# Dealing a backbone's dependent steps into separate gaps of its expert gathers, and moving half a search one tile on

## The chip, the cores and the metric

The kernel runs on one core of one Trainium2 chip, in float32. The metric is device microseconds of one execution. One launch computes the whole step.

## The reference, cut to what matters

Two trunk layers act on a prompt of 128 tokens and, apart from it, on 256 sample tokens that read cached context. A layer is: modulated RMSNorm, one input projection, four mixers beside each other (gated convolution, latent attention, bidirectional retention, pooling), an output projection with gated residual; then RMSNorm and a product-key expert retrieval. The retrieval decides the time:

```python
q = (xt @ w_q).reshape(T, PEER_HEADS, 2, PEER_HALF)
s = jnp.einsum('thpd,hpnd->thpn', q, subkeys)
s1, i1 = lax.top_k(s[:, :, 0], PEER_TOPK)          # 8 heads, 16 of 128 keys, twice
s2, i2 = lax.top_k(s[:, :, 1], PEER_TOPK)
cand = (s1[..., :, None] + s2[..., None, :]).reshape(T, PEER_HEADS, PEER_TOPK * PEER_TOPK)
top_s, sel = lax.top_k(cand, PEER_TOPK)
eidx = jnp.take_along_axis(cidx, sel, axis=-1)
gates = jax.nn.softmax(top_s.astype(jnp.float32), axis=-1)
a = jnp.einsum('td,thkd->thk', xb, u_tab[eb])       # 128 rows of 1024 for each token
coef = gb.astype(xb.dtype) * jax.nn.gelu(a)
y = jnp.einsum('thk,thkd->td', coef, v_tab[eb])     # and 128 more
```

## The kernel before, in words

The work is cut into six tiles of 128 tokens, in the order 0 (prompt, layer 0), 1 and 2 (sample, layer 0), 3 (prompt, layer 1), 4 and 5 (sample, layer 1). `m` numbers the four blocks that go through the mixers together: tile 0; tiles 1 and 2; tile 3; tiles 4 and 5.

**Gathers.** Each tile has 128 picks. For each, GpSimd's queue issues one indirect DMA for the u row of all 128 tokens (512 KB) and one for the v row; u of pick n is followed by v of pick n - 4. There are 8 u buffers (`U_SLOTS`) and 7 v buffers (`V_SLOTS`), so the queue stops when the next u buffer hasn't been read by its dot (line 2203, VectorE) or the next v buffer hasn't been added (TensorE, line 1290, with a diagonal of coefficients that ScalarE builds, line 1688; or VectorE, line 2196). The picks are taken in groups of four, 32 groups to a tile (`NG`). At a group VectorE does four dots, adds the v rows of the group before that are its own, and multiplies coefficients (line 2208); TensorE adds the rest one position later.

**Gaps.** Before each group of tile t lies a gap, in which the engines do pieces of the work that the next tiles need. The pieces are called beats: a stage such as `("mla", 1)` is written as a generator in each engine's program, and beat i is what lies between two of its yields. One list, `schedule()`, gives the order of beats and groups; every engine walks through it in that order and does its part of each beat. So in one gap a beat whose PE part waits for a DVE part of the beat ahead of it holds up both engines' queues. Semaphores keep it right in any order of the gaps.

The stages: `ln` (norm; beat 0 VectorE, 1 transposes, 2 the token-major copy), `in` (projection: `zm`, `wide`, `rvg` are products with a weight block, `turn` transposes), `mla`, `ret`, `conv`, `pool` (mixers), `out` (beat 0 gate, then one product for each half and tile), `q` (query), `score`, `topk` (a half search of four heads in 19 beats, on VectorE; three parts in tile 0), `gatey`, `finish`. Tile 0's list holds the search's rest, projection, mixers, output and query of tiles 1 and 2 and half the search of tile 1; tile 1's the other half, all of tile 2's search and layer 1's modulation; tile 2's the projection, mixers, query of tile 3 and both halves of tile 3's search; tile 3's those of tiles 4 and 5 and half the search of tile 4; tile 4's the rest.

**Dealing.** `along(t, work)` deals a tile's list, in order, into gaps 1 to 29 of its 32. `loads` gives each beat a planned time on PE and on DVE; `shares` gives the planned time of a gap with its group, for the best number n of v rows on VectorE:

```python
ROW_US, ADD_US, DOTS_US = 2.1, 1.3, 5.4
PACE_US = 9.6
return min((max(PACE_US, pe + ROW_US * (G - n), dve + DOTS_US + ADD_US * n), n) for n in range(G))
```

A gap takes beats until this exceeds the level, and the level is the lowest, in steps of 0.1, at which all of the list fits. `VECTOR_SHARE` keeps n for each group. A level is thus a planned time of the fullest gaps; before the change it is 14.3 for tile 0, 11.5 for tile 1, 13.8 for tile 2, 12.9 for tile 3 and 10.7 for tile 4. A half search is planned as 33.9 us of VectorE.

**Weights.** SP's queue loads w_mod, w_in, w_out and peer_w_q in blocks of 2 MB, in quarters, through a ring of six quarters (`wring`); a quarter is loaded when the one that held its place has been used.

Of the kernel before, what the change touches and what calls it, by code (L numbers as in the profile page):

```python
# [341 lines left out]
def mixers(m):  # L342

    one = "mla ret mla ret mla ret mla ret mla ret ret mla ret conv mla mla ret mla pool ret mla pool"
    two = "mla ret mla ret mla mla ret mla ret mla mla ret mla mla mla mla conv mla ret mla pool mla ret mla ret mla pool mla ret mla"
    return woven(one if len(TILES[m]) == 1 else two, {"mla": ("mla", m), "conv": ("conv", m), "ret": ("ret", m), "pool": ("pool", m)})

def queries(m):

    ts = TILES[m]
    if len(ts) == 1:
        got = woven("out out out ln ln", {"out": ("out", m), "ln": ("ln", 2, ts[0])})
# [35 lines left out]
def schedule():
# [15 lines left out]
    def plain(stages):  # L405

        return [beat for _, beat in beats_of(stages)]

    def along(t, work):

        work = [(loads(stage)[i], (stage, i)) for stage, i in work]

        def deal(level):

            gaps, left = [[] for _ in range(NG)], list(work)
            for i in range(1, NG - TAIL):
                pe = dve = 0.0
                while left:
                    p, v = left[0][0]
                    if gaps[i] and shares(pe + p, dve + v)[0] > level:  # L420
                        break
                    pe, dve = pe + p, dve + v
                    gaps[i].append(left.pop(0)[1])
            return None if left else gaps

        level = shares(0.0, 0.0)[0]
        while deal(level) is None:
            level += 0.1
        got = []
        for i, gap in enumerate(deal(level)):  # L430
            got += gap + [("groups", t, i, i + 1)]
        return got

    ln_0 = [beat for _, beat in beats_of([("ln", 1, 0)])]
    order = [beat for _, beat in beats_of([("start", 0)] + mod_stages(0, range(2)))] + ln_0[:1]
# [4 lines left out]
    for k, beat in enumerate(project_0[IN_FIRST:]):  # L440
        n = len(project_0) - IN_FIRST
# [6 lines left out]
    for g, n in (1, IN_SECOND), (2, IN_THIRD):  # L448
# [3 lines left out]
        for k in range(n):  # L452
# [2 lines left out]
    order += along(0, late + mixers(1) + queries(1) + search(1, 1, 1) + plain([("gatey", 0)]))  # L455
    order += along(1, plain([("finish", 0)] + choose(1)[2:] + choose(2) + mod_stages(1, range(1, 12))
                            + [("modscale", 1, 1), ("modscale", 1, 2), ("keys", 1), ("decay", 1), ("gatey", 1)]))
    order += along(2, plain([("finish", 1), ("ln", 1, 4), ("ln", 1, 3), ("in", 2)]) + mixers(2) + queries(2) + search(2, 3, 2)
                   + plain([("gatey", 2)]))
    order += along(3, plain([("finish", 2), ("ln", 1, 5), ("in", 3)]) + mixers(3) + queries(3) + search(3, 4, 1) + plain([("gatey", 3)]))  # L460
    order += along(4, plain([("finish", 3)] + choose(4)[2:] + choose(5) + [("gatey", 4)]))
    order += along(5, plain([("finish", 4), ("gatey", 5)]))
    order += [beat for _, beat in beats_of([("finish", 5)])]
# [1907 lines left out]
```

How the kernel before makes its waits and increments, by code:

```python
        @block.sync  # L842
# [5 lines left out]
            def weight(n):  # L848
                what, layer, cc, last = BLOCKS[n]
                rows = a[what][layer].rearrange("(k p) n -> p k n", p=P)
                for j in range(QUARTERS):
                    q = QUARTERS * n + j
                    if held_by[q] is not None:
                        m, k = divmod(held_by[q], QUARTERS)
                        if k < QUARTERS - 1:
                            sp.wait_ge(w_used, (QUARTERS - 1) * m + k + 1)
                        else:
                            key = BLOCKS[m][3]
                            sp.wait_ge(bank_filled[slot(*key)], use(*key))
                    off = 0
                    for c0, w in cc:
                        sp.dma_start(quarter_home(q)[:, :, off:off + w], rows[:, 2 * j:2 * j + 2, c0:c0 + w])\
                          .then_inc(w_landed[slot_of[q]], 16)
                        off += w
# [14 lines left out]
            for stage, i, *_ in ORDER:  # L880
                if stage == "groups" or i:
                    continue
                if stage == ("keys", 1):
                    sp.wait_ge(picked_ready, nth("picked", (2, 1)))
                    sp.wait_ge(mixed_ready, nth("mixed", TILES[1][-1]))
                    layer_constants(1)
                if stage == ("finish", 3):
                    sp.wait_ge(y_conv_ready, nth("y_conv", 3))
                    sp.dma_start(normf, a["norm_f"].partition_broadcast(P)).then_inc(normf_landed, 16)
```

## Time and profile before

| | us |
|---|---|
| median of 3 runs | 2504.9 |
| lowest and highest | 2500.81, 2513.5 |
| the profiled execution | 2511.5 |
| its span on the core | 2509.7 |
| first coef multiply (line 2208), last | 193.2, 2492.4 |
| busy: PE, DVE, ACT, POOL | 1908.9, 1689.6, 559.7, 1523.5 |
| moved by the DMA engines | 939.90 MB |

The span is the time from the first to the last instruction that the profile shows. A group's place in the trace is read from the start of its coef multiply: 193.2 is group 0 of tile 0, and 628.5, 1027.6, 1428.4, 1844.3 and 2177.4 are group 0 of tiles 1 to 5. The interval between two of them is a gap with its group. The DMA share of a stretch is the mean busy share of the core's 16 DMA engines as the profile counts it, which goes slightly above 1 where their packets overlap.

### The profile page before, as it was taken

What the parts mean: (1) busy time and instruction counts of PE and PEld (TensorE: products, weight loads), DVE (VectorE), ACT (ScalarE), POOL (GpSimd) and SP (SyncE); (2) the same over time, 40 slices, a digit from 0 to 9 for tenths busy, and PEclk for the clock granted to TensorE, in tenths of its full rate; (3) what the DMA queues carried; (4) which work ended last, traced back from release to release, by engine and by line L of the source; (5) the groups of instructions that cost most, each with busy time, mean ns of one, the idle gap of its engine ahead of it and who ended that gap; (6) DMA issues with size and microseconds to landing.
All of it is one profiled execution on the core that took longest, in us unless ns stands there. A gap on an engine that the chain in (4) does not pass through costs nothing.

```text
span 2509.7 us, 19519 instructions
## 1 busy us (share of the span) xinstructions
PE 1908.9 (76%) x5234; PEld 843.7 (34%) x5234; DVE 1689.6 (67%) x3772; ACT 559.7 (22%) x1378; POOL 1523.5 (61%) x1562
## 2 busy tenths in 40 slices
PE   7888987777777667686777778687777777777776
PEld 3443444343322122333333334345333222222222
DVE  0348785867999546657779658685978885555444
ACT  2431233211221002212312212412222211111111
POOL 2015665656777345566756756575777777677774
PEclk9889987889999777897888898898899999999999
DMA  9949997999999999899999999799999999999997
GB/s 338 388 154 385 400 344 275 367 347 370 409 409 409 399 378 387 344 399 408 367 407 380 391 397 378 274 375 344 374 407 409 409 409 409 401 410 410 409 409 300
DMA packets 299043, 939.90 MB, mean 375 GB/s; under 512 B 33764, under 2 KB 47432, under 8 KB 298936
## 3 DMA queue, kind: packets, MB, share of 16 engines
q0 software_dynamic: 222496, 809.28, 82.8%
q1 hardware_dynamic: 74376, 127.39, 14.0%
q10 hardware_dynamic: 2064, 2.00, 0.2%
q8 instruction: 44, 0.72, 0.1%
q14 instruction: 63, 0.52, 0.1%
HBM read 936.55 MB, written 2.00 MB: 374 GB/s over the span
## 4 chain that ended last, share of the span: by engine, by line
DVE 28%; DMA 27%; PE 18%; POOL 11%; issue 8%; ACT 4%; SPq 0%; DVEq 0%; ACTq 0%; POOLq 0%
DVE ubuf L2203 13%; DMA vbuf<-in_peer_v_dram,eidx 12%; DMA ubuf<-in_peer_u_dram,eidx 7%; PE ysum L1290 6%; POOL ubuf L2260 6%; POOL vbuf L2260 5%; DMA wring<-in_w_mod_dram 4%; DMA wring<-in_w_in_dram 3%; PE bank L990 3%; DVE acc L2196 3%; PE bank L1252 2%; PE bank L1213 1%; PE bank L1232 1%; PE bank L929 1%; DVE scratch L2076 1%
## 5 line engine op out<-in xcount | busy, mean ns | idle before, releaser
L1290 PE MATMUL ysum<-vbuf,diag 128*128 128x512 f32 x2364 | 1206.5, 648 | 343.6 <-DMA vbuf<-in_peer_v_dram,eidx 200.4
L2203 DVE CUSTOM_DVE_ANT_0 ubuf<-ubuf,h_bank 128x1024 f32<-128x1024 f32 x768 | 906.8, 1218 | 287.9 <-DMA ubuf<-in_peer_u_dram,eidx 275.4
L2260 POOL DMA_INDIRECT vbuf<-in_peer_v_dram,eidx x768 | 764.3, 995 | 516.4 <-PE ysum L1290 303.4
L2260 POOL DMA_INDIRECT ubuf<-in_peer_u_dram,eidx x768 | 745.9, 971 | 418.2 <-issue 201.5
L1290 PEld LDWEIGHTS ysum<-vbuf,diag 128*128 128x128 f32 x2364 | 448.5, 203 | 1056.7 <-issue 550.9
L1677 ACT ACTIVATE act_dot<-dot 128x4 f32<-128x4 f32 x192 | 39.4, 205 | 1139.6 <-DVE dot L2203 1137.2
L2196 DVE SCALAR_TENSOR_TENSOR acc<-vbuf,coef,acc 128x1024 f32<-128x1024 f32 x171 | 219.4, 1283 | 67.3 <-DMA vbuf<-in_peer_v_dram,eidx 56.4
L1688 ACT ACTIVATE diag<-ident,coef 128x128 f32<-128x128 f32 x591 | 202.6, 393 | 226.8 <-DVE coef L2208 164.7
L990 PE MATMUL bank<-wring,hT 128*128 128x512 f32 (+1 forms) x424 | 193.0, 606 | 31.0 <-DMA wring<-in_w_in_dram 23.3
L990 PEld LDWEIGHTS bank<-wring,hT 128*128 128x128 f32 x424 | 82.5, 199 | 133.8 <-issue 89.8
L2208 DVE TENSOR_TENSOR coef<-act_dot,gates 128x4 f32<-128x4 f32 x192 | 31.2, 162 | 100.4 <-ACT act_dot L1677 100.4
L929 PE MATMUL bank<-wring,cond 128*32 128x512 f32 x224 | 62.4, 792 | 43.9 <-DMA wring<-in_w_mod_dram 43.9
L1213 PE MATMUL bank<-wring,hT 128*128 128x512 f32 x184 | 81.1, 593 | 0.5 <-DMA wring<-in_w_out_dram 0.5
L1252 PE MATMUL bank<-hT,wring 128*128 128x256 f32 x256 | 62.8, 406 | 18.7 <-ACTq L1419 10.2
L2072 DVE MAX8 scratch<-scratch 128x8 f32<-128x128 f32 (+1 forms) x144 | 36.8, 323 | 53.7 <-ACTq L1651 53.0
L2203 DVE DVE_READ_ACCUMULATOR2_ANT dot<- 128x1 f32 x768 | 63.1, 82 | 0.0
L1252 PEld LDWEIGHTS bank<-hT,wring 128*128 128x128 f32 x256 | 51.9, 205 | 30.6 <-ACTq L1419 10.6
L1786 DVE TENSOR_TENSOR modc<-bank,cols 128x8 f32<-128x8 f32 x21 | 3.5, 167 | 85.9 <-PE bank L942 85.9
L1677 ACT ACT_TABLE_LOAD x40 | 51.3, 1283 | 23.2 <-DVE dot L2203 17.7
L1213 PEld LDWEIGHTS bank<-wring,hT 128*128 128x128 f32 x184 | 34.9, 191 | 44.5 <-issue 43.1
L2074 DVE FIND_INDEX8 scratch<-scratch 128x8 uint32<-128x128 f32 (+1 forms) x144 | 44.6, 330 | 0.0
L2080 DVE FIND_INDEX8 scratch<-scratch 128x8 uint32<-128x128 f32 (+1 forms) x144 | 44.6, 329 | 0.0
(300 smaller groups left out, 1312.4 us busy)
## 6 DMA issues: line engine op xcount, KB each, us to landing
wring<-in_w_mod_dram SPq DMA_DIRECT2D x60, 512.0 KB, 14.2
wring<-in_w_in_dram SPq DMA_DIRECT2D x40, 512.0 KB, 13.1
wring<-in_w_out_dram SPq DMA_DIRECT2D x30, 512.0 KB, 11.7
wring<-in_peer_w_q_dram SPq DMA_DIRECT2D x26, 512.0 KB, 10.6
ubuf<-in_peer_u_dram,eidx POOLq DMA_INDIRECT x768, 9.9
vbuf<-in_peer_v_dram,eidx POOLq DMA_INDIRECT x768, 10.1
ubuf<-in_w_mod_dram SPq DMA_DIRECT2D x22, 512.0 KB, 11.6
vbuf<-in_w_mod_dram SPq DMA_DIRECT2D x14, 512.0 KB, 11.5
```

The source lines that it names most:

```text
L929: mm = pe.matmul(ps[g:g + 32, :], cond[:, 2 * k:2 * k + 32], quarter(n, k, slice(0, 512)), start=(k < 4), stop=(k >= 4))
L990: mm = pe.matmul(ps[:, 0:width], hT[:, k, span([t])], quarter(n, k, slice(0, width)), start=(k == 0), stop=(k == DC - 1))
L1213: mm = pe.matmul(ps[:, :], yT[:, k, cc], quarter(n, k, slice(0, 512)), start=(k == 0), stop=(k == DC - 1))
L1252: mm = pe.matmul(ps[:, 0:T], quarter(n, k, slice(P * i, P * i + P)), hT[:, k, span(TILES[m])], start=(k == 0), stop=(k == DC - 1))
L1290: mm = pe.matmul(ysum[:, b, :], diag[:, (n - 1) % DIAGS, :], vbuf[:, pick % V_SLOTS, 512 * b:512 * b + 512], start=first and r == rows[0], ...
L1677: act.activation(act_dot[:, :], dot[:, :], ACT.Gelu_apprx_tanh).then_inc(gelu_done, 1)
L1688: act.activation(diag[:, (n - 1) % DIAGS, :], ident[:, :], ACT.Copy, scale=coef[:, i % 2, r:r + 1]).then_inc(diag_built, 1)
L2074: each(lambda k: dve.max_index(idx[k][:, 0:8], vals[k][:, 0:8], src[k]))
L2080: each(lambda k: dve.max_index(idx[k][:, 8:16], vals[k][:, 8:16], src[k]))
L2196: dve.scalar_tensor_tensor(out=acc[:, :], in0=vbuf[:, n % V_SLOTS, :], scalar=coef[:, i % 2, r:r + 1], in1=acc[:, :], op0=ALU.mult, op1=AL ...
L2203: dve.tensor_tensor_reduce(ubuf[:, n % U_SLOTS, :], ubuf[:, n % U_SLOTS, :], h2_bank[:, :, :].rearrange("p b n -> p (b n)"), 1.0, 0.0, ALU ...
L2260: pool.indirect_dma_start(buf[:, n % slots, :], None, rows, bass.IndirectOffsetOnAxis(eidx[:, t % 2, p:p + 1], 0))\
```

## The change

Three things, in the planner alone. `needs(beat)` names for a beat the beats whose result it needs soon after they are issued, and `along` closes a gap when the next beat needs one that the gap already holds. `beside_search` weaves a half search between the eight projection beats of tile 5. And tile 3's second half search (the prompt tile of layer 1) leaves tile 2's list (`search(2, 3, 2)` becomes `search(2, 3, 1)`) and is woven into tile 3's projection. Conditions that end in `and False` do nothing.

```diff
--- before.py
+++ after.py
@@ -382,8 +382,64 @@
     return got[:4] + rows_of(m) + got[4:]
 
 
+def beside_search(m, t, g):
+
+    project = [(("in", m), i) for i in range(len(beats(("in", m))))]
+    picking = [(("topk", t, g), i) for i in range(len(beats(("topk", t, g))))]
+    got, n = [], len(project)
+    for k, beat in enumerate(project):
+        got += [beat] + picking[len(picking) * k // n:len(picking) * (k + 1) // n]
+    return got
+
+
 def choose(t):
     return [("score", t), ("topk", t, 0), ("topk", t, 1)]
+
+
+def needs(beat):
+
+    stage, i = beat
+    kind, *a = stage
+    before = [(stage, i - 1)]
+    if kind == "ln":
+        which, t = a
+        m = M_OF[t]
+        if i == 0 and which == 2 and False:
+            return [(("out", m), len(TILES[m]) + 1 + TILES[m].index(t))]
+        return before
+    if kind in ("ret", "pool", "finish"):
+        return before
+    if kind == "modcol" and False:
+        return [(("modrow", *a), 0)]
+    if kind == "out" and i == 1:
+        return [((name, *a), len(beats((name, *a))) - 1) for name in ("mla", "ret", "pool", "conv")]
+    if kind == "q":
+        if len(TILES[a[0]]) == 1 and i >= 2:
+            return [(stage, i - 2)]
+        return [(("ln", 2, t), 1) for t in TILES[a[0]]] if i == 0 else []
+    if kind == "score":
+        return [(("q", M_OF[a[0]]), len(beats(("q", M_OF[a[0]]))) - 1)]
+    if kind == "topk" and i == 0:
+        return [(("score", a[0]), len(beats(("score", a[0]))) - 1)]
+    if kind == "in":
+        key = projection(a[0])[i]
+        if key[0] == "turn":
+            return [(stage, projection(a[0]).index(("wide", *key[1:])))]
+        return [(("ln", 1, t), 1) for t in PROJ[a[0]]] if i == 0 else []
+    if kind != "mla":
+        return []
+    m = a[0]
+    nt, n = len(TILES[m]), 0
+    got = []
+    if nt <= i < 2 * nt:
+        got = [i - nt]
+    elif 2 * nt <= i < 4 * nt:
+        got = [i - 1] if i % 2 else [(i - 2 * nt) // 2 + nt, i - 1]
+    elif i < 4 * nt + 2 and i >= 4 * nt:
+        got = list(range(nt, 2 * nt))
+    elif i >= 4 * nt + 2:
+        got = [i - 1] + ([4 * nt, 4 * nt + 1] if (i - 4 * nt - 2) % 4 == 0 else [])
+    return [(stage, j) for j in got]
 
 
 def schedule():
@@ -416,8 +472,10 @@
             for i in range(1, NG - TAIL):
                 pe = dve = 0.0
                 while left:
-                    p, v = left[0][0]
+                    (p, v), beat = left[0]
                     if gaps[i] and shares(pe + p, dve + v)[0] > level:
+                        break
+                    if any(other in needs(beat) for other in gaps[i]):
                         break
                     pe, dve = pe + p, dve + v
                     gaps[i].append(left.pop(0)[1])
@@ -455,9 +513,9 @@
     order += along(0, late + mixers(1) + queries(1) + search(1, 1, 1) + plain([("gatey", 0)]))
     order += along(1, plain([("finish", 0)] + choose(1)[2:] + choose(2) + mod_stages(1, range(1, 12))
                             + [("modscale", 1, 1), ("modscale", 1, 2), ("keys", 1), ("decay", 1), ("gatey", 1)]))
-    order += along(2, plain([("finish", 1), ("ln", 1, 4), ("ln", 1, 3), ("in", 2)]) + mixers(2) + queries(2) + search(2, 3, 2)
+    order += along(2, plain([("finish", 1), ("ln", 1, 4), ("ln", 1, 3), ("in", 2)]) + mixers(2) + queries(2) + search(2, 3, 1)
                    + plain([("gatey", 2)]))
-    order += along(3, plain([("finish", 2), ("ln", 1, 5), ("in", 3)]) + mixers(3) + queries(3) + search(3, 4, 1) + plain([("gatey", 3)]))
+    order += along(3, plain([("finish", 2), ("ln", 1, 5)]) + beside_search(3, 3, 1) + mixers(3) + queries(3) + search(3, 4, 1) + plain([("gatey", 3)]))
     order += along(4, plain([("finish", 3)] + choose(4)[2:] + choose(5) + [("gatey", 4)]))
     order += along(5, plain([("finish", 4), ("gatey", 5)]))
     order += [beat for _, beat in beats_of([("finish", 5)])]
```

## Rows read from the trace of the kernel before

**Rows 1.** The page: DMA busy in tenths in 40 slices, all packets, GpSimd's queue.
```profile
DMA  9949997999999999899999999799999999999997
...
DMA packets 299043, 939.90 MB, mean 375 GB/s; under 512 B 33764, under 2 KB 47432, under 8 KB 298936
...
q0 software_dynamic: 222496, 809.28, 82.8%
```

**Rows 2.** By stretch: length; busy PE, PEld, DVE, ACT, POOL; PE clock, DMA share, GB/s.
```profile
193.20:323.10 129.90, 112.71 (x279) 50.19 (x277) 102.55 (x264) 31.41 (x65) 75.47 (x78) 0.95 1.02 393
323.10:450.60 127.50, 102.32 (x376) 56.92 (x376) 93.31 (x189) 41.59 (x97) 72.90 (x72) 0.85 0.84 306
450.60:542.30 91.70, 65.68 (x252) 44.26 (x252) 59.99 (x95) 20.73 (x47) 52.84 (x49) 0.87 0.95 356
542.30:628.50 86.20, 61.29 (x132) 25.88 (x132) 69.03 (x182) 17.41 (x46) 60.40 (x64) 0.90 0.98 369
628.50:1027.60 399.10, 286.13 (x728) 102.68 (x728) 285.76 (x693) 66.64 (x176) 249.22 (x258) 0.85 1.02 399
1027.60:1070.50 42.90, 32.82 (x87) 16.76 (x88) 29.62 (x47) 15.89 (x34) 19.73 (x20) 0.85 0.83 312
1070.50:1201.00 130.50, 101.41 (x251) 46.82 (x249) 93.12 (x152) 28.75 (x67) 85.88 (x83) 0.83 1.03 404
1201.00:1285.60 84.60, 60.83 (x202) 30.43 (x202) 57.82 (x95) 22.15 (x50) 51.27 (x50) 0.86 0.99 376
1285.60:1428.40 142.80, 105.89 (x220) 44.52 (x220) 119.58 (x340) 27.37 (x74) 101.37 (x105) 0.87 1.00 388
1428.40:1529.50 101.10, 77.37 (x183) 34.45 (x183) 64.86 (x120) 23.69 (x51) 56.21 (x57) 0.86 1.04 401
1529.50:1663.90 134.40, 104.65 (x368) 55.85 (x368) 98.76 (x182) 39.99 (x95) 79.90 (x80) 0.87 0.86 318
1663.90:1763.00 99.10, 72.06 (x252) 46.91 (x252) 67.38 (x106) 21.75 (x50) 60.59 (x57) 0.85 0.93 354
1763.00:1844.30 81.30, 62.81 (x148) 27.61 (x148) 66.55 (x180) 17.87 (x48) 60.05 (x64) 0.92 1.01 396
1844.30:2177.40 333.10, 253.82 (x552) 92.11 (x552) 251.66 (x643) 64.16 (x177) 248.17 (x258) 0.98 1.03 408
2177.40:2492.40 315.00, 245.16 (x505) 86.94 (x506) 163.98 (x291) 51.50 (x157) 226.00 (x241) 0.98 1.02 407
```

**Rows 3.** The same view: tile 2's search gaps, one of them, and two bare groups.
```profile
1305.50:1388.60 83.10, 60.62 (x128) 25.94 (x128) 79.45 (x227) 16.02 (x41) 56.28 (x57) 0.85 0.98 379
1316.90:1330.00 13.10, 7.10 (x16) 2.96 (x16) 12.49 (x28) 4.30 (x8) 7.70 (x9) 0.88 1.03 410
1388.60:1393.70 5.10, 4.37 (x5) 1.83 (x6) 4.80 (x9) 1.48 (x5) 3.75 (x4) 0.50 0.93 324
1400.80:1411.00 10.20, 10.20 (x25) 4.56 (x24) 5.06 (x10) 1.81 (x5) 7.70 (x9) 1.00 1.03 411
```

**Rows 4.** The same view: a pair of gaps of tile 3, and two single ones.
```profile
1554.60:1574.30 19.70, 15.58 (x66) 8.42 (x66) 18.82 (x36) 4.42 (x11) 14.21 (x15) 1.00 1.03 409
1605.10:1626.40 21.30, 14.39 (x83) 8.13 (x81) 10.90 (x18) 8.28 (x18) 11.07 (x12) 0.94 0.72 247
1742.30:1763.00 20.70, 13.35 (x79) 10.39 (x77) 10.13 (x21) 3.76 (x8) 11.50 (x12) 0.93 0.71 254
```

**Rows 5.** Waits in 1605.1 to 1626.4, 1742.3 to 1763.0: total, times, longest.
```profile
DVE stat L1917 <- PE bank L1076: 9.9, 1, 9.9
...
DVE scratch L2072 <- ACTq L1651: 10.3, 1, 10.3
```

**Rows 6.** Groups by line: busy us, mean ns of one, idle before, releasers.
```profile
L1290 PE MATMUL ysum<-vbuf,diag 128*128 128x512 f32 x2364 | 1206.5, 648 | 343.6 <-DMA vbuf<-in_peer_v_dram,eidx 200.4 <-ACT diag L1688 109.0 <-DVEq L2154 33.8
...
L990 PE MATMUL bank<-wring,hT 128*128 128x512 f32 (+1 forms) x424 | 193.0, 606 | 31.0 <-DMA wring<-in_w_in_dram 23.3 <-ACTq L1419 7.5
...
L1076 PE MATMUL bank<-scratch 96*128 96x384 f32 (+1 forms) x44 | 16.4, 528 | 11.1 <-ACTq L1523 11.1
```

## The prediction

> **What bounds the kernel now.** I read the page first. The sixteen DMA engines are busy nearly everywhere [rows 1]: the slices with fewer than 9 tenths lie in the head, in tile 0's and tile 3's work and at the very end, and of 939.90 MB, 809 MB are the gathered expert rows. Then I cut the span at the start of a group's last VectorE step, the coef multiply of line 2208, and asked for the busy time of each stretch [rows 2]. Tile 5 has nothing in its gaps: 31 groups and its first take 315.0 us at DMA share 1.02 and 407 GB/s, and one group of 4 u rows and 4 v rows takes 10.2 us (the row 1400.8 to 1411.0 of [rows 3]). A share of 1.03 is therefore a full DMA. In every stretch the DMA idles for length x (1 - share/1.03), and since the bytes don't change, only this idle time can be won or lost. From [rows 2]:
> - tile 0: projection and searches (193.2 to 323.1) 1.3 us; mixers and first output product (to 450.6) 127.5 x (1 - 0.84/1.03) = 23.5; second half of the output product and query (to 542.3) 7.1; search (to 628.5) 4.2.
> - tile 1: 4 in all. Tile 4 and tile 5: about 0 and 3.
> - tile 2: first three gaps 42.9 x (1 - 0.83/1.03) = 8.3; projection and most mixers 0; output and query 3.3; the two searches of tile 3 (1285.6 to 1428.4) 4.2.
> - tile 3: first gaps and projection 0; mixers (1529.5 to 1663.9) 134.4 x (1 - 0.86/1.03) = 22.2; output and query 99.1 x (1 - 0.93/1.03) = 9.6; search 1.6.
>
> So some 86 us of the span are idle DMA inside gaps, and 62 of these are in the mixers and the output and query parts of tiles 0 and 3. The head of 193 us is not touched.
>
> Why it idles there: single gaps stand out. The gaps 1605.1 to 1626.4 and 1742.3 to 1763.0 take 21.3 and 20.7 us at share 0.72 and 0.71 [rows 4], and there are two more like them, before group 12 of tile 3 and before group 16 of tile 0. VectorE is busy for 10.9 and 10.1 us of them. In the first it stands still for 9.9 us in line 1917, the row maximum of the scores (mla beat 14), until TensorE has made them; in the same gap mla beat 13 went before it. In the second, it waits 10.3 us for ScalarE's score copies (line 1651), which follow the query's last two beats, in that gap too [rows 5]. Behind that waiting VectorE instruction lie the gap's four dots, so no u row is freed and GpSimd's queue stops. A beat and what it feeds, in one gap, go through PE, ACT and DVE in series; in two gaps TensorE does its part while VectorE is still at the dots before.
>
> **The change, part by part.** *No instruction is added or removed.* Beats keep their order but for tile 3's first half search; banks, weight blocks and SP's order stay. What moves is the place of each group between them, and with it how many v rows VectorE adds (`shares`).
>
> *The new plan, worked.* The rule costs gaps, and 29 must do. In a two-tile mixer, each ret beat needs the one before, and mla 5, 6, 7, 10 to 17 each their predecessor. Dealt out, the mixers make 14 gaps: (mla0 ret0 mla1), (ret1 mla2 mla3), (ret2 mla4), (ret3 mla5), (mla6 ret4), (mla7 mla8 mla9), (mla10 conv), (mla11 ret5), (mla12 pool0), (mla13 ret6), (mla14 ret7), (mla15 pool1), (mla16 ret8), (mla17 out0), whatever the level; the first is shared with the projection. Before, tile 0 did the last 13 in 9 gaps. Then ln beat 1 and q beat 0, q's last beat and the score, and the score and the search must part. To fit, the level rises:
> - tile 0: from 14.3 to 18.1. The projection has 6 gaps instead of 9, each some 18 planned us full of search work (up to 12.2), out 1 and 2 share a gap, and tile 1's search is in 3 gaps.
> - tile 3: from 12.9 to about 18.5: finish and ln 2 gaps, projection with the moved half search 4, mixers 13, output, query and score 7, search of tile 4 in 3.
> - tile 2: from 13.8 to about 14.5 although it loses a half search; tile 3's first half is in 4 gaps.
> - tile 1: nothing changes (score and search were in two gaps already). Tile 4: one search beat moves on, and its DMA is full: 0.
>
> *Mixers, the gain.* A gap with a link isn't bad as such: tile 2's mixers (to 1201.0) have links and share 1.03, and 1554.6 to 1574.3, with light links, 1.03 [rows 2, 4]. What costs are links into the scores. With the rule TensorE starts them while VectorE does the dots before; but they take 5 us themselves (528 ns each, [rows 6]; 8 pieces), so a part of the wait stays. Upper bound of the gain: all 23.5 and 22.2 us; lower: nothing, if the wait only moves one gap on. I take 9 us left in each: -14.5 and -13.2.
>
> *Output and query, the gain.* The 10.3 us wait of VectorE goes: the score has a gap whose dots don't wait for it. Of 7.1 and 9.6 us I leave 4 and 3.6: -3 and -6. Two output beats in a gap are cheap: planned at 8 us each, 8 matmuls of the shape of the projection's (606 ns) are 4.8 [rows 6].
>
> *Packed ends, the loss.* One half search: the seven gaps 1305.5 to 1388.6 took 83.1 us [rows 3]; the bare group takes 5.1 (1388.6 to 1393.7). 83.1 - 7 x 5.1 = 47.4 us for 53.4 planned, a factor 0.89, so a half search of 33.9 planned costs 30.1. The DMA would have needed 7 x 10.24 = 71.7 for these gaps; they were 11.4 over, at share 0.98 (idle 4.0): rows in flight and free buffers covered 7.4 us. Three gaps: 30.1 + 15.3 = 45.4, 14.7 over 30.7, less 7.4: 7.3 idle, in tile 0 and in tile 3. Four gaps (tile 2): 50.5 - 41.0 - 7.4 = 2.1. Against 4.2, 1.6 and 4.2 now: +3.1, +5.7, -2.1. If the cover is gone when they begin, 7.4 more in each.
>
> *Projection of tile 0.* Six gaps need 6 x 10.24 + 10.5 MB of w_in at 410 GB/s (25.6) = 87 us of DMA. VectorE: 48.0 planned x 0.89 + 6 x 5.1 + 8 rows x 1.3 (planned) + 5 for the first mixer beats = 88. TensorE: 10 beats of 8 x 606 ns, 16 rows x 2 x 648 ns and the transposes [rows 6], some 80. Three engines even, and one waits for another: between 1 and 16 idle, nearer the low end as this stretch, almost as even, has 1.3 now. I take 5: +4.
>
> *Tile 3's moved half search.* It leaves the stretch 1285.6 to 1428.4 for one whose DMA is full with weights. Four gaps need 41.0 + 25.6 = 66.6 us of DMA; VectorE 30.1 + 20.4 + 6 = 57. Hidden, +1; its picks are due only at group 16. If weights come late, it is the VectorE of tile 0's case, up to +10.
>
> *Tile 2's rest.* ln 4 and ln 3 are spread over three gaps and the projection starts after them: 8.3 to 4; output and query 3.3 to 2: -5.6.
>
> GpSimd's share: in a packed gap VectorE is full. Between 1316.9 and 1330.0 it is busy for 12.49 of 13.1 us and the DMA moves 410 GB/s [rows 3]: a full VectorE doesn't hold back the gathers. The Trainium skill says otherwise of some instructions (SBUF — State Buffer, Who interferes with whom): GpSimd, which writes the descriptors of its own DMAs, is locked out while VectorE runs in a two-port mode. [...]
>
> **Sum.** Tile 0: -14.5 - 3 + 3.1 + 4 = -10.4. Tile 2: -5.6 - 2.1 = -7.7. Tile 3: -13.2 - 6 + 5.7 + 1 = -12.5. Together -30.6: the profiled execution's 2511.5 us (span 2509.7) would be 2481. It lies 6.6 above the median of 2504.9, against which the forecast is 2504.9 - 30.6 = 2474.
>
> **Rivals.** (1) *It gives back what it wins*: waits just move to the next gap (half of the mixers' gain, 14, stays away) and packed ends find no cover (+15): 2503. For it speaks that the level rises by 3.8 and 5.6 planned us; against it, that much of the idle sits in four gaps. (2) *It wins more*: mixers and query like tile 2's, 2 us left in each, ends as computed: 2474 - 18 = 2456. For: tile 2's row at 1.03. Against: the scores' own 5 us. (3) *Slower*: the six packed projection gaps of tile 0 (and the four of tile 3) don't overlap: TensorE waits for weights of two blocks in a gap, then VectorE for it. At 23 us a gap they are 138 us for 87 of DMA, 51 idle instead of 5, tile 3 +10: 2474 + 56 = 2530. It decides from 20 us a gap on, where the gain is gone (33 idle less the 5 counted is 28). Against: 193.2 to 323.1 has share 1.02. (4) *Gathers starved by VectorE*: each of the ten gaps with a packed search would hold back its search (11 us less 7.4 cover): 10 x 4 = 40 us, 2514. Against it the row above; the page named there is its reason.
>
> **Chances.** Forecast 0.60 (its own range 2461 to 2490), rival 1 0.18, rival 2 0.12, rival 3 0.08, rival 4 0.02. A measurement tells 0.5% (12.5 us) from no change: faster is below 2492.4, which the forecast and rival 2 are, 0.72; same 0.20 (rivals 1 and 4); slower 0.08. The range 2456 to 2506 leaves out rival 3, rival 4 and the outer half of rival 2.
>
> **What would show it.** Right: no gap of the mixers over 16 us without weights, share above 0.95 in tile 3's mixers, line 1917's waits under 5 us, no 10 us wait of line 2072; the last three search gaps of tiles 0 and 3 at 15 us each with share near 0.85. Wrong: line 1917 still waits 9 us; or the first six gaps of tile 0 last over 20 us with a share under 0.9. The forecast falls if the cover of 7.4 us, read in one stretch, isn't there after the query gaps, or if the gaps take other beats than I dealt.

## The result, and the profile after

| | before | after |
|---|---|---|
| median, same chip, us | 2507.4 (4 runs) | 2441.55 (4 runs, 2432.93 to 2454.35) |
| ratio | | 0.974, 95% interval 0.969 to 0.979 |
| profiled execution, span | 2511.5, 2509.7 | 2444.46, 2442.7 |
| granted TensorE clock over the span | 0.90 | 0.924 |

The kernel became 66 us faster. The direction was forecast; the size was more than twice the forecast's 30.6 us and lies outside the range, which ended at 2456.

The page of the kernel after: DMA busy in tenths in 40 slices, all packets, GpSimd's queue. Below them the group of VectorE's MAX8, the first instruction of a search, with the time that it waited for ScalarE's score copies.

```profile
DMA  9959999999999999999999999999999999999997
...
DMA packets 299043, 939.90 MB, mean 385 GB/s; under 512 B 33764, under 2 KB 47432, under 8 KB 298936
...
q0 software_dynamic: 222496, 809.28, 84.4%
...
L2130 DVE MAX8 scratch<-scratch 128x8 f32<-128x128 f32 (+1 forms) x144 | 36.8, 324 | 13.8 <-ACTq L1709 12.9
```

The same group in the kernel before:

```profile
L2072 DVE MAX8 scratch<-scratch 128x8 f32<-128x128 f32 (+1 forms) x144 | 36.8, 323 | 53.7 <-ACTq L1651 53.0
```

Of the 53.0 us, 37.4 lay behind the head, in four waits; the 12.9 us of the kernel after are one wait, in the head. The three slices with a 7 or an 8 between the head and the end [rows 1] are gone. The same bytes move at 385 instead of 375 GB/s.

The stretches that answer to [rows 2], in the kernel after: tile 0's projection, mixers, output and query, search; tile 1; tile 2's first gaps, projection, mixers, output and query, search; tile 3's first gaps, projection, mixers, output and query, search. Columns as there.

```profile
187.90:298.10 110.20, 92.38 (x237) 41.76 (x235) 86.26 (x244) 27.52 (x55) 54.30 (x54) 0.95 0.95 358
298.10:433.50 135.40, 114.88 (x404) 60.62 (x405) 115.22 (x217) 42.71 (x108) 103.55 (x102) 0.92 1.00 385
433.50:520.80 87.30, 73.27 (x262) 45.86 (x261) 63.44 (x97) 22.49 (x53) 55.02 (x51) 0.92 1.02 397
520.80:593.60 72.80, 52.70 (x137) 23.46 (x135) 58.77 (x169) 15.79 (x38) 53.26 (x56) 0.92 1.00 393
593.60:997.20 403.60, 287.62 (x728) 102.14 (x728) 285.76 (x693) 66.71 (x177) 250.28 (x258) 0.86 1.01 395
997.20:1028.40 31.20, 24.01 (x57) 11.15 (x58) 25.73 (x45) 14.89 (x34) 21.98 (x22) 0.77 1.01 392
1028.40:1116.10 87.70, 81.33 (x203) 37.02 (x201) 51.82 (x74) 15.80 (x35) 49.86 (x48) 0.96 0.99 375
1116.10:1214.00 97.90, 65.25 (x173) 28.72 (x173) 75.01 (x140) 24.28 (x64) 73.30 (x75) 0.84 1.03 409
1214.00:1303.10 89.10, 65.56 (x189) 31.35 (x190) 58.12 (x88) 18.84 (x46) 60.51 (x58) 0.85 1.03 405
1303.10:1381.70 78.60, 55.89 (x136) 23.00 (x135) 63.42 (x179) 15.66 (x41) 53.22 (x57) 0.95 1.02 406
1381.70:1400.30 18.60, 15.92 (x40) 7.71 (x41) 17.55 (x31) 8.05 (x19) 13.90 (x15) 0.86 1.03 409
1400.30:1478.60 78.30, 64.77 (x161) 28.57 (x159) 55.29 (x178) 17.98 (x38) 33.60 (x35) 0.94 1.00 375
1478.60:1612.40 133.80, 112.68 (x399) 60.32 (x400) 115.15 (x216) 42.72 (x108) 103.35 (x100) 0.92 1.00 389
1612.40:1703.30 90.90, 75.76 (x266) 47.14 (x265) 63.48 (x96) 22.59 (x53) 56.13 (x53) 0.91 0.96 366
1703.30:1776.70 73.40, 53.79 (x137) 23.91 (x136) 58.76 (x170) 15.81 (x39) 53.86 (x56) 0.90 1.00 386
```

**How to read them.** The last column is a better ruler than the one before it. A bare group moves 4.19 MB in 10.24 us, 409.6 GB/s, so a stretch loses length x (1 - GB/s / 409.6). Tile 0's mixers before [rows 2]: by share 127.5 x (1 - 0.84/1.03) = 23.5 us, but by rate 127.5 x (1 - 306/409.6) = 32.2. The table uses the rate, all from [rows 2] and the rows above; the forecast's terms stand beside it. Two things are to be kept in mind. Where weights ride along in packets of 1 and 2 KB, a full DMA has a somewhat lower rate (1428.4 to 1529.5 before has share 1.04 and 401 GB/s [rows 2]), so part of a projection's figure is not idle time; the weights are the same before and after. And the stretches don't hold quite the same beats at their ends: before, those of the mixers end with the first output product, after, with the output's gate.

| us lost against 409.6 GB/s | before | after | change | forecast |
|---|---|---|---|---|
| tile 0, projection | 5.3 | 13.9 | +8.6 | +4 |
| tile 0, mixers | 32.2 | 8.1 | -24.1 | -14.5 |
| tile 0, output and query | 12.0 | 2.7 | -9.3 | -3 |
| tile 0, search | 8.5 | 3.0 | -5.5 | +3.1 |
| tile 2, first gaps to query | 18.9 | 9.8 | -9.1 | -5.6 |
| tile 2, search | 7.5 | 0.7 | -6.8 | -2.1 |
| tile 3, first gaps and projection | 2.1 | 6.6 | +4.5 | +1 |
| tile 3, mixers | 30.1 | 6.7 | -23.4 | -13.2 |
| tile 3, output and query | 13.5 | 9.7 | -3.8 | -6 |
| tile 3, search | 2.7 | 4.2 | +1.5 | +5.7 |
| sum | 132.8 | 65.4 | -67.4 | -30.6 |

Head and tile 1 together take 591.5 us for 592.3, tiles 4 and 5 the same within 1 us. So the gain lies in the three tiles that the change touches, and 47.5 us of it in the two stretches of the mixers.

The waits of VectorE in tile 3's mixers, 1478.6 to 1612.4, in the kernel after (total us, times, longest), answering to [rows 5]:

```profile
DVE ubuf L2261 <- DMA ubuf<-in_peer_u_dram,eidx: 9.2, 9, 1.6
DVE stat L1816 <- ACT stat L1402: 3.1, 2, 2.7
DVE coef L2266 <- ACT act_dot L1735: 2.4, 4, 1.6
DVE scratch L1960 <- PE bank L1096: 0.3, 1, 0.3
DVE ubuf L2261 <- DVE scratch L1923: 0.2, 1, 0.2
```

The row maximum (line 1975 now, 9.9 us before) is not in the list at all: it doesn't wait. What VectorE waits for most is a u row, so the DMA paces it. How the scores of mla beat 14 come about now, in tile 0's gap ahead of that of the beat (start and length in us):

```profile
382.00 1.22 DVE L2261 CUSTOM_DVE_ANT_0 ubuf<-ubuf,h_bank 128x1024 f32<-128x1024 f32 x1 [2.02 <-DMA ubuf<-in_peer_u_dram,eidx]
383.85 2.75 PE L1134 MATMUL bank<-scratch 96*128 96x384 f32 x8
385.12 1.22 DVE L2261 CUSTOM_DVE_ANT_0 ubuf<-ubuf,h_bank 128x1024 f32<-128x1024 f32 x1 [1.88 <-DMA ubuf<-in_peer_u_dram,eidx]
```

TensorE makes all eight in 2.75 us while VectorE waits for a u row and does a dot, and the row maximum finds them ready at 389.0. The mixers themselves did not get shorter: tile 0's stretch takes 135.4 us, 127.5 before. But it holds 13 gaps in place of 9, so 13 groups of gathers ride on it. Its rate times its length is 52.1 MB instead of 39.0.

The search's last three gaps, in tile 0 and in tile 3, and the middle one of tile 0's alone:

```profile
520.80:565.80 45.00, 31.32 (x93) 14.30 (x91) 42.95 (x141) 10.08 (x22) 32.47 (x33) 0.95 1.00 394
1703.30:1748.00 44.70, 32.74 (x93) 15.05 (x92) 42.92 (x141) 10.10 (x23) 32.17 (x33) 0.93 0.99 384
534.10:549.00 14.90, 11.49 (x36) 5.12 (x35) 14.39 (x51) 1.59 (x5) 11.33 (x12) 1.00 1.03 409
```

They take the 45.4 us that were worked out, but not at share 0.85. 45.0 us at 394 GB/s are 17.7 MB; three groups need 12.6. The other 5.1 MB, 12.5 us of DMA time, are rows that the queue owed. These 12.5 us are the cover of the trio. The one short gap ahead, with the score beat alone, takes 5.3 us, 4.9 less than its rows need, so the queue enters the trio further behind. In tile 3 that short gap, 1698.1 to 1703.3, runs at share 0.44 itself: it is already lost time there.

### The profile page after: what moved, and what is told of

Same layout as the page of the kernel before. It is cut to its first block, busy times and chain, and to the rows that moved or that the text cites. A ratio compares the mean times of both kernels' runs of the same rounds, so it can differ in the third digit from the quotient of the medians.

```text
span 2442.7 us, 19610 instructions
## 1 busy us (share of the span) xinstructions
PE 1891.5 (77%) x5282; PEld 830.8 (34%) x5282; DVE 1675.6 (69%) x3760; ACT 556.4 (23%) x1384; POOL 1532.8 (63%) x1562
## 4 chain that ended last, share of the span: by engine, by line
DMA 31%; DVE 25%; PE 20%; POOL 10%; issue 7%; ACT 3%; SPq 0%; DVEq 0%; ACTq 0%; POOLq 0%
DMA vbuf<-in_peer_v_dram,eidx 13%; DVE ubuf L2261 12%; DMA ubuf<-in_peer_u_dram,eidx 10%; PE ysum L1348 7%; POOL ubuf L2318 5%; POOL vbuf L2318 5%; PE bank L1048 5%; DMA wring<-in_w_mod_dram 4%; DMA wring<-in_w_in_dram 3%; PE bank L1271 2%; PE bank L1310 2%; DVE acc L2254 2%; PE bank L987 1%; DVE scratch L2186 1%; DVE scratch L2138 1%
## 5 line engine op out<-in xcount | busy, mean ns | idle before, releaser
L2318 POOL DMA_INDIRECT ubuf<-in_peer_u_dram,eidx x768 | 754.9, 983 | 407.7 <-issue 199.7
L1735 ACT ACTIVATE act_dot<-dot 128x4 f32<-128x4 f32 x192 | 39.4, 205 | 1104.6 <-DVE dot L2261 1102.1
L1746 ACT ACTIVATE diag<-ident,coef 128x128 f32<-128x128 f32 x603 | 207.5, 393 | 231.7 <-DVE coef L2266 159.0
L2254 DVE SCALAR_TENSOR_TENSOR acc<-vbuf,coef,acc 128x1024 f32<-128x1024 f32 x159 | 204.0, 1283 | 65.0 <-DMA vbuf<-in_peer_v_dram,eidx 55.8
L1310 PE MATMUL bank<-hT,wring 128*128 128x256 f32 x256 | 57.0, 381 | 3.1 <-DMA wring<-in_peer_w_q_dram 3.1
L1735 ACT ACT_TABLE_LOAD x37 | 47.5, 1283 | 20.2 <-DVE dot L2261 15.4
L2130 DVE MAX8 scratch<-scratch 128x8 f32<-128x128 f32 (+1 forms) x144 | 36.8, 324 | 13.8 <-ACTq L1709 12.9
## 6 DMA issues: line engine op xcount, KB each, us to landing
wring<-in_w_in_dram SPq DMA_DIRECT2D x40, 512.0 KB, 10.7
vbuf<-in_w_mod_dram SPq DMA_DIRECT2D x14, 512.0 KB, 11.5
```

Of the source, the lines that this page charges most:

```text
L1310: mm = pe.matmul(ps[:, 0:T], quarter(n, k, slice(P * i, P * i + P)), hT[:, k, span(TILES[m])], start=(k == 0), stop=(k == DC - 1))
L1735: act.activation(act_dot[:, :], dot[:, :], ACT.Gelu_apprx_tanh).then_inc(gelu_done, 1)
L1746: act.activation(diag[:, (n - 1) % DIAGS, :], ident[:, :], ACT.Copy, scale=coef[:, i % 2, r:r + 1]).then_inc(diag_built, 1)
L2254: dve.scalar_tensor_tensor(out=acc[:, :], in0=vbuf[:, n % V_SLOTS, :], scalar=coef[:, i % 2, r:r + 1], in1=acc[:, :], op0=ALU.mult, op1=AL ...
L2318: pool.indirect_dma_start(buf[:, n % slots, :], None, rows, bass.IndirectOffsetOnAxis(eidx[:, t % 2, p:p + 1], 0))\
```

## The experiments

All are the kernel after with small edits; line numbers are its own. Each ratio is to the kernel before as timed beside that run. "No move" means that tile 3's second half search stays in tile 2:

```diff
-    order += along(2, ... search(2, 3, 1)
+    order += along(2, ... search(2, 3, 2)
-    order += along(3, plain([("finish", 2), ("ln", 1, 5)]) + beside_search(3, 3, 1) + mixers(3) ...
+    order += along(3, plain([("finish", 2), ("ln", 1, 5), ("in", 3)]) + mixers(3) ...
```

Length of each tile (from one group 0 to the next) in the profiled executions, and the timed ratio to the kernel before. Heads vary between 187 and 197 us from one execution to the next, so tiles are compared, not spans. Tiles vary too: tile 1 has the same gaps in all thirteen kernels and takes 397.3 to 403.6 us, and tile 0, which is the same in "after" and "rule only", takes 405.7 and 410.1. A few us in one tile mean nothing by themselves.

| | tile 0 | tile 2 | tile 3 | median us | ratio (95%) |
|---|---|---|---|---|---|
| before | 435.3 | 400.8 | 416.0 | 2504 to 2507 | 1 |
| after | 405.7 | 384.4 | 395.0 | 2441.6 | 0.974 (0.969 to 0.979) |
| rule only | 410.1 | 417.6 | 390.0 | 2475.6 | 0.988 (0.986 to 0.991) |
| move only | 433.0 | 385.1 | 419.8 | 2500.5 | 0.998 (0.996 to 1.000) |
| mla links | 431.1 | 402.1 | 414.5 | 2507.3 | 1.000 (0.998 to 1.002) |
| other links | 417.5 | 412.3 | 403.8 | 2489.2 | 0.993 (0.990 to 0.995) |
| packed ends | 430.0 | 399.6 | 415.7 | 2502.6 | 0.998 (0.997 to 1.000) |
| score gap only | 426.9 | 399.3 | 415.6 | 2497.4 | 0.998 (0.996 to 0.999) |
| no score gap | 429.2 | 380.5 | 415.3 | 2479.7 | 0.991 (0.989 to 0.993) |
| heavy links | 413.1 | 383.8 | 396.3 | 2453.7 | 0.981 (0.979 to 0.983) |
| output price | 410.7 | 380.3 | 407.6 | 2459.1 | 0.983 (0.980 to 0.985) |
| from the scores on | 419.5 | 381.8 | 407.4 | 2465.6 | 0.985 (0.982 to 0.988) |
| less softmax | 413.8 | 385.4 | 393.8 | 2448.7 | 0.979 (0.976 to 0.982) |

**Rule only**, with no move. 

> The rule alone; both half searches of tile 3 stay in tile 2's list (highest planned gap there 17.7 us instead of 14.4). Theory A (the links inside gaps cost it, and the time to be won is what the gathers' rate shows, not the DMA share): tile 0 takes some 405 us from its group 0 to tile 1's as in the changed kernel, tile 3 some 395, tile 2 some 395 of the 401 before; in all 50 to 60 us faster than before, ratio 0.976 to 0.980. Theory B (the moved half search gives a good part of the 66 us): 30 us faster or less, ratio 0.988 or more, and tile 2 no faster than before.

Measured 0.988, as theory B had it; theory A was right on tiles 0 and 3, which keep their gain, and wrong on tile 2, which gets 17 us longer than before. It must hold two half searches, and the rule leaves them six gaps. The projection's five gaps, then the first three and the last three of the searches' gaps, and the last one alone:

```profile
1028.70:1126.80 98.10, 81.38 (x208) 36.75 (x206) 44.74 (x70) 19.34 (x38) 42.76 (x43) 0.94 0.90 332
1296.90:1341.40 44.50, 27.64 (x60) 10.77 (x59) 42.72 (x142) 8.58 (x20) 24.24 (x25) 0.88 0.92 361
1341.40:1385.90 44.50, 29.83 (x64) 13.45 (x64) 42.72 (x142) 7.27 (x18) 23.42 (x24) 0.77 0.79 283
1369.20:1385.90 16.70, 9.62 (x16) 3.90 (x16) 15.88 (x35) 4.31 (x8) 7.70 (x8) 0.70 0.70 252
```

The packed projection loses 98.1 x (1 - 332/409.6) = 18.6 us, against 7.4 in the kernel after. The trios measure the cover. Both keep VectorE busy for 42.72 us of 44.5. The first moves 16.1 MB, 3.5 more than its three groups need. The second moves 12.6, exactly its three groups: nothing is owed any more, and the trio wastes what it takes beyond three times 10.24 us, 44.5 - 30.7 = 13.8 us. In that window GpSimd waits 14.7 us for dots to free u buffers. In these two trios the cover was a debt that could be repaid once.

**Move only**, the rule's condition replaced by `False`. 

> The half search moved, no rule; levels 14.3, 12.5 and 13.3. Theory A: tile 0 unchanged at 435 us, tile 2 loses its idle time at the end (7.7 us by rate), tile 3 unchanged: 5 to 12 us faster, ratio 0.995 to 0.998. Theory B: 25 us or more faster, ratio below 0.990.

Measured 0.998, at the edge of theory A. Tile 2 wins 15.7 us; the other tiles move by less than tiles vary. By the timed medians the two parts alone make some 29 + 4 us and together 66, so half of the gain is in their meeting. By the tiles of the profiled executions it is less: 34 + 14 us apart and 67 together, so some 18 us. Where it lies is clear: in tile 2, which is 33 us shorter in "after" than in "rule only".

**Mla links**: the rule asked of `mla` beats alone, no move.

```diff
-                    if any(other in needs(beat) for other in gaps[i]):
+                    if beat[0][0] == "mla" and any(other in needs(beat) for other in gaps[i]):
```

> The rule for attention beats only, no half search moved; levels 16.6, 14.2, 14.4. Theory A: the mixers of tiles 0 and 3 lost 32 and 30 us by rate, nearly all through attention's links: 35 to 45 us faster (ratio 0.982 to 0.986). Theory C (retention, query, score and norm links matter as much): under 25 us.

Nothing was gained: 1.000, where theory A had 35 to 45 us. The mixers after their first gaps do run well (first row: 113.2 us at 380 GB/s, against 306 before), and the time comes back beside them: in a gap with four projection beats, in the mixers' own first full gap, and in one with a norm's transposes and three query beats.

```profile
331.00:444.20 113.20, 92.20 (x308) 45.81 (x306) 94.23 (x178) 37.38 (x91) 86.86 (x84) 0.89 0.99 380
...
271.00:293.60 22.60, 21.74 (x57) 9.82 (x56) 10.62 (x19) 5.73 (x9) 7.54 (x9) 1.00 0.79 302
313.40:331.00 17.60, 16.21 (x50) 10.15 (x50) 12.09 (x29) 2.65 (x10) 8.15 (x9) 0.69 0.66 233
504.20:521.30 17.10, 13.43 (x51) 11.17 (x52) 8.65 (x13) 4.66 (x13) 5.71 (x5) 0.77 0.70 278
```

**Other links**: the rule for all but `mla`, no move (the same line with `!=`). 

> The rule for all beats but attention's; levels 15.7, 17.2, 14.1. Theory A: the query and score waits go (12 us in tile 0 and 13.5 in tile 3 by rate, of which 10 are won), and the norm's in tile 2 (5): 10 to 20 us faster (ratio 0.992 to 0.996), with the 9 us waits for scores' row maximum still there. Theory C: over 30 us.

Measured 0.993, as theory A had it: the links outside the mixers' attention, which the forecast priced at 9 us in the output and query stretches and 5.6 in tile 2, win about half of what the whole rule wins alone. With "mla links" at nothing, the shares don't add up either way.

**Packed ends**: no rule, no move; only the searches of tiles 1 and 4 are kept back to gaps 27 to 29, which may reach 17.2.

```diff
-                    if gaps[i] and shares(pe + p, dve + v)[0] > level:
+                    if gaps[i] and shares(pe + p, dve + v)[0] > (17.2 if t in (0, 3) and i >= 27 else level):
...
+                    if t in (0, 3) and i < 27 and (beat[0] == ("topk", t + 1, 0) or beat[0] == ("score", t + 1) and i < 26):
```

> No rule, nothing moved; only the last search of tiles 0 and 3 is held back to gaps 27 to 29 and packed there at the changed kernel's level, behind a gap that still holds three query beats and the score. Theory P (as predicted: free buffers cover 7 us of a packed end): the three gaps take 45 us, the DMA idles for about 7 us in each of the two ends, 3 to 10 us slower than before, ratio 1.001 to 1.004. Theory D (the light score gap ahead of it lets the queue fill its buffers, and without it a packed end is uncovered): 12 to 15 us idle in each end, 10 to 20 us slower, ratio 1.004 to 1.008.

Measured 0.998, no loss; both theories had one. The gap ahead of them in tile 0, and both trios:

```profile
527.30:544.50 17.20, 17.20 (x88) 13.22 (x87) 8.55 (x13) 4.14 (x9) 8.18 (x8) 0.93 0.74 250
544.50:589.00 44.50, 27.69 (x81) 13.10 (x79) 42.72 (x142) 9.54 (x22) 27.31 (x28) 0.91 0.92 359
1763.00:1807.50 44.50, 29.79 (x81) 14.06 (x79) 42.71 (x142) 9.55 (x22) 27.64 (x29) 0.83 0.90 339
```

Here the score shares a gap with query beats, as before the change. The trios lose 44.5 x (1 - 359/409.6) = 5.5 and 7.7 us, the 7.3 of the forecast. The cover is 8.3 and 6.1 us. The forecast's 7.4 was read by share; by rate the same gaps [rows 3] lose 83.1 x (1 - 379/409.6) = 6.2 us and give 11.4 - 6.2 = 5.2. Behind the kernel after's score gap of 5.3 us the cover is 4 to 5 us larger than here. What makes up for the loss must lie in the gaps in front, which are lighter; that was not shown gap by gap.

**Score gap only**: no move, the rule for `score` and `topk` alone.

```diff
+                    if beat[0][0] in ("score", "topk") and any(other in needs(beat) for other in gaps[i]):
```

> The kernel before, with the rule applied to two beats alone: the score beat, which has to stand in a later gap than the last query product, and the first beat of a search, which has to stand in a later gap than its score beat. Everything else, the levels of the planner too, stays within 1.2 us of before (14.4, 13.7, 13.3). Theory A (the score gap is a buffer: a light gap between the queries and the search lets the queue fill its buffers, so the packed search gaps behind it stay covered, and the heavy gap with queries, score and search in it is gone): the gaps with the score cease to be over 25 us, tiles 0 and 3 lose 8 to 15 us each over their bytes, together 15 to 30 us, ratio 0.989 to 0.994. Theory B (the score's own gap is worth something only when the rest of the mixers is spread too, because with levels as before the stalls lie in the mixers and the queries): under 6 us, ratio 0.998 to 1.002. The kernel with the whole change but without this part lost 38 of 66 us, so A has the better chance, 0.65 to 0.35.

Measured 0.998, 7 us: theory B's ratio, and far below theory A, which had the better chance. Tile 0's score and search do run full, and it wins 8.4 us; tile 3 wins nothing. The mixers' gaps are as before. The search of tile 0, and two of its mixers' gaps:

```profile
535.40:587.20 51.80, 36.78 (x102) 15.47 (x100) 47.91 (x150) 11.34 (x27) 37.47 (x38) 1.00 1.03 408
391.20:414.10 22.90, 16.49 (x58) 8.20 (x57) 11.30 (x24) 9.81 (x21) 11.82 (x13) 0.87 0.67 235
424.00:445.70 21.70, 20.16 (x59) 9.58 (x57) 9.84 (x14) 1.80 (x4) 11.50 (x12) 1.00 0.83 286
```

In the gap from 391.2 VectorE waits 8.7 us in line 1975 for the scores.

**No score gap**: the whole change, the rule not asked of `score` and `topk`. 

> The changed kernel with the rule taken off the score and the search's first beat alone; they join the query's last beats (levels 17.7, 13.3, 18.1). Theory D: VectorE waits again for the score copies, some 10 us, in tiles 0 and 3, and the packed searches behind start uncovered: 15 to 30 us slower than the changed kernel, ratio to before 0.980 to 0.986. Theory P: 5 us slower than it at most, ratio 0.974 to 0.977.

```diff
+                    if beat[0][0] not in ("score", "topk") and any(other in needs(beat) for other in gaps[i]):
```

Measured 0.991; 38 of the 66 us are lost, more than theory D's 15 to 30. Four query beats, the score and three search beats land in one gap. That gap in tile 0 and in tile 3, the three behind it in tile 3, and VectorE's longest wait in each:

```profile
510.40:549.50 39.10, 24.06 (x119) 18.71 (x117) 14.53 (x53) 4.54 (x11) 11.50 (x12) 0.83 0.75 276
1709.20:1743.10 33.90, 21.72 (x119) 17.24 (x117) 14.49 (x52) 4.53 (x11) 11.46 (x12) 0.87 0.55 203
1743.10:1782.50 39.40, 27.59 (x60) 12.37 (x60) 37.99 (x103) 9.26 (x21) 24.48 (x24) 0.81 0.83 286
```

```profile
DVE scratch L2130 <- ACTq L1709: 24.2, 1, 24.2
```

```profile
DVE scratch L2130 <- ACTq L1709: 19.1, 1, 19.1
```

The planned time of that gap is 17.2 us, its real one 39.1 and 33.9. The plan adds up PE's time and DVE's apart and takes the larger; the link makes them follow one another. The gaps behind it have nothing to catch up: 39.4 us at 286 GB/s is 11.3 MB for three groups.

**Heavy links**: the whole change, but of the `mla` beats only those that are the first of a group of four heads' scores; `ret`, `pool`, `finish` free. 

> The half search moved; the rule for the two score beats of attention (mla 10 and 14), projection turns, norms, output, query, score and search; the light links of attention, retention and pooling may share a gap (levels 15.0, 13.2, 14.9 instead of 18.1, 14.4, 18.5). Theory H (only the links into the scores cost the mixers time): mixers as in the changed kernel, projection of tile 0 5 us better: ratio to before 0.968 to 0.975. Theory L (every link in a gap costs, since each gap has to stay at the gathers' pace): mixers 10 to 20 us worse per tile, ratio 0.980 to 0.988.

Measured 0.981, theory L's ratio, 12 us behind. The planner's level falls from 18.1 to 15.0 and tile 0's projection runs full, but the mixers of tile 0 lose it again. Their worst two gaps, the first with (ret 5, mla 12, pool 0, mla 13, ret 6):

```profile
369.70:382.90 13.20, 10.03 (x70) 8.30 (x71) 10.18 (x20) 7.23 (x15) 3.74 (x5) 0.65 0.65 254
382.90:400.00 17.10, 14.53 (x42) 6.49 (x40) 12.01 (x24) 9.16 (x19) 12.51 (x12) 0.90 0.83 285
```

The same beats but ret 5 take two gaps and 19.1 us in the kernel after (369.7 to 388.8, share 1.01, 406 GB/s). The split costs 5.9 us of elapsed time and carries one more group, which needs 10.24 us anyway: that is what a split wins, 4.3 us, without any wait over 3 us to be seen.

**Output price**: the whole change, each output product planned at 4.9 us, near what its 8 matmuls take, instead of 8. 

> The changed kernel, with an output beat planned at 4.9 us instead of 8, as measured; three of them then share a gap, tile 0's projection has 7 gaps instead of 6 (levels 17.3, 14.4, 17.3). Theory A (each packed gap of tile 0's projection idles the DMA): 3 to 8 us faster than the changed kernel, ratio to before 0.971 to 0.973. If the output gap (three beats, a norm) stalls instead: no change, 0.974 or more.

```diff
+        got = [got[0]] + [(4.9, 1.4) for w, _ in got[1:]]
```

Measured 0.983, slower than the kernel after, against theory A. Three products and a norm beat fall into one gap of 30.5 us (tile 0) and 31.5 us (tile 3) at share 0.91 and 0.90. The second of them moves 31.5 us x 339 GB/s = 10.7 MB, against 4.19 for a group's rows. A price nearer to TensorE's own time made the plan worse.

**From the scores on** and **less softmax**: the whole change with the rule lifted from `ret`, `pool`, `finish` and the first `mla` beats, and then also from the second beat of each four.

```diff
+                    if ((beat[0][0] == "mla" and beat[1] >= 4 * len(TILES[beat[0][1]]) + 2) or beat[0][0] in ("ln", "in", "out", "q", "score", "topk")) and ...
```

> The whole change, with the rule taken from the first beats of the mixers (those before the softmax scores, which are short, and of which the plan showed several in one gap without a stall) and kept for the beats from the scores on, for ln, in, out, queries, score and search. Levels 17.2, 13.3 and 16.1 in place of 18.1, 14.4 and 18.5. Theory A (only links from the scores on cost a stall): the mixer gaps stay at a DMA share over 0.95 and the lower levels give the lighter search gaps as a gain, 2430 to 2442 us, ratio 0.970 to 0.975. Theory B (the light links in front stall too, as in the run that kept the heavy links alone): a gap of four or more linked mixer beats over 20 us at a share of about 0.8, 2448 to 2458 us, ratio 0.978 to 0.982. Chances 0.45 and 0.55.

> As the kernel that keeps the rule from the scores on, but the second beat of each group of four there (the softmax of a group of heads, which needs the scores of the beat in front) may share a gap with what it needs. Levels 15.7, 13.2, 15.7. Theory A (the stall is that of the transposed weights' beat, not of the softmax): as the other, ratio 0.970 to 0.975. Theory B (each link from the scores on costs 3 to 5 us in its gap): four such links in each of tiles 0 and 3 give 10 to 20 us back in all, ratio 0.978 to 0.983. Chances 0.35 and 0.65.

Measured 0.985 and 0.979: both lose, the first more than either theory had, and more than the second, though it frees fewer links. Its levels are 17.2 and 16.1, the other's 15.7 and 15.7. In the first, ret 1, mla 2, mla 3 and ret 2 share a gap of 17.6 us, and a packed projection gap takes 22.0:

```profile
310.00:327.60 17.60, 16.21 (x48) 10.00 (x48) 12.08 (x29) 2.64 (x10) 7.71 (x9) 0.66 0.63 209
266.20:288.20 22.00, 21.11 (x56) 9.52 (x55) 13.21 (x20) 5.14 (x9) 8.16 (x9) 1.00 0.83 317
```

No run beat the kernel after.

## Why the prediction was wrong

**What held.** The deal worked out is the kernel's own, gap by gap, with levels 18.1, 14.4 and 18.5. The mechanism is as told: line 1975's wait is gone, the score copies' 10.3 us wait too, no gap of the mixers without weights takes over 14.0 us, and the three search gaps take 45.0 and 44.7 us for 45.4. Tile 0's and tile 3's packed projections lose more than was forecast (+8.6 and +4.5 us for +4 and +1) and far less than in rival 3; tile 0's six gaps take 110.2 us, where the forecast had some 92 and rival 3 138.

**The steps that failed are sizes of terms of the sum.** Of the 36.8 us between -30.6 and -67.4, the mixers make 19.8, the packed ends of tiles 0 and 3 12.8, tile 0's output and query 6.3 and tile 2 8.2; the other stretches came out 10.3 worse than forecast.

1. *The mixers' gain* (-14.5 and -13.2) was mis-sized: -24.1 and -23.4. Two errors, some 5 us each in either tile. The pool was read from the DMA share ("length x (1 - share/1.03)"), 23.5 and 22.2 us, where the rate gives 32.2 and 30.1: in a starved stretch the share counts the DMA as fuller than what it moves. The forecast's own formula says for the kernel after 135.4 x (1 - 1.00/1.03) = 3.9 us left, and 3.9 in tile 3; I had left 9, for the scores' own 5 us. They take 2.75 us, since the 528 ns of one overlap the next (busy 16.4 us for 44 [rows 6]), and TensorE makes them in the gap before, beside the dots (the three lines from 382.0 above). The gap of mla beat 14 then takes 13.2 us and loses nothing, 409 GB/s between neighbours of 11.5 and 8.0 us; that of beat 10 and the one behind it lose 1.3 us each. Over tiles 0 to 4 the pool was 144 us by rate (the table's 132.8, 10.3 in tile 1, 1.3 in tile 4). The forecast said 86; its own terms for these tiles add up to 89.
2. *The packed ends* (+3.1 and +5.7) came out as -5.5 and +1.5. Half of the miss in tile 0 and a quarter in tile 3 is the ruler again: the search stretches lost 8.5 and 2.7 us before, not 4.2 and 1.6. The rest is the cover of 7.4 us, read where the score shared a gap: it is 12.5 and 11.2 behind a score gap that takes 5.3 us, so 3.0 and 4.2 us are lost and not 7.3. "Packed ends" loses 5.5 and 7.7 us where that gap is missing, and "rule only" shows cover 0 in the second trio.
3. *Output and query, tile 0* (-3): -9.3. The pool was 12.0 us by rate, not 7.1, and 2.7 are left, not 4. Tile 3's (-6) came out at -3.8: of the 9.7 us left there, 3.7 are the score gap at share 0.44 and 4.6 the two gaps of the query before it. What the link of query, score and search is worth under the new levels is another matter and more than either term: "no score gap" gives 38 us, since a planner that fills its gaps to 18 makes the wait for the score copies 24.2 us where it was 10.3.

4. *Tile 2* (-7.7): -15.9. It lost 26.4 us before by rate; the forecast had 15.8 by share.

**What the forecast did not ask** is how the rule and the move need each other. It priced both together, so this is not an error of its sum; but the rule alone makes tile 2 17 us longer.

**The rivals.** Number 2, "it wins more", was right in direction and, at 2456, too small. It left 2 us in each mixers' and query stretch out of a pool by share. By rate these four pools are 8.7, 7.9, 4.9 and 3.9 us larger, which would have brought it to 2431; in truth 8.1, 6.7, 2.7 and 9.7 us are left in them, not 2. Number 1 (given back) happens when the rule covers a part of the links: "mla links" is that rival, at 1.000. Number 3 needed projection gaps over 20 us; two gaps of tile 0 and two of tile 3 are so long, and they hold about half of the 13.9 and 6.6 us lost there. Number 4 is refuted: from 534.1 to 549.0 VectorE is busy for 14.39 of 14.9 us and the DMA moves 409 GB/s.
The Trainium skill (Perfetto Trace Analysis, Identifying the Most-Contended Engine) advises judging DMA by HBM utilization, which is bytes moved, and not by occupancy, because sixteen engines make occupancy misleading. The rows agree: share 0.84 of 1.03 is 82%, 306 of 409.6 GB/s is 75%. I had read both columns and built the sum on the wrong one.

**Left open.** Why some packets last longer in a starved stretch, so that share and rate part. The traces show which: of the 4 KB packets of the gathers in 1605.1 to 1626.4 before, the median takes 159 ns, much as in a full stretch (162 from 2200 to 2490), but one in eight takes over 165, up to 1484, and the mean is 190 instead of 163. What these long ones wait for isn't recorded. Nor was the debt measured by itself, with a short gap put ahead of a full trio and nothing else changed; it is read from six trios (cover 12.5 and 11.2 us after, 8.3 and 6.1 in "packed ends", 8.5 and 0 in "rule only") that differ in other things too. The granted clock rose from 0.85 to 0.92 in tile 0's mixers and from 0.87 to 0.92 in tile 3's [rows 2]; how much of the gain it gives or follows from wasn't separated.

## What to carry to other kernels

Where a kernel's bound is a stream of transfers and compute is dealt into its gaps, price a gap by the series of its linked steps, and the stream by bytes over the full rate, stretch by stretch. Look at what lies ahead of a packed stretch: three gaps of 45 us together caught up 11 to 12.5 us behind a gap of 5 us, 6 to 8.5 behind longer ones and nothing behind another packed trio. Try the parts of such a change together before you judge one: the rule alone gave less than half of what both gave, the move alone a few us.

## What the runs showed of the hardware

The DMA share and the rate part most where the stream is starved: gathers alone at full speed have 1.02 to 1.03 with 407 to 411 GB/s [rows 2, 3], and 1605.1 to 1626.4 before has 0.72 of 1.03, 70%, with 247 of 409.6 GB/s, 60% [rows 4]. With weights in smaller packets beside them a full DMA has 1.04 with 401 (a 2 KB packet takes 87 ns there and a 4 KB packet 165). And GpSimd issues its gathers undisturbed beside a VectorE that is 97% busy with MAX8, FIND_INDEX8, MATCH_REPLACE8 and the dots, in the gap named above.
